# Two products with the same weights made one product of 512 columns, from block 66 of the experts' input on

### What does this kernel compute?

```python
act = jax.nn.gelu(jnp.einsum('thkd,td->thk', u[eid], tb), approximate=False)
return jnp.einsum('thk,thkd->td', g * act, v[eid])
```

### What does the change do?

From block 66 on, the matmuls of high u with high x and of high u with low x are one matmul: the weights are loaded once, the moving columns are both parts (2 x 256), and the sums go to the two halves of a bank. The 16 matmuls of low u with high x are added to the first half as before. ScalarE copies the second half to SBUF (`keep_rest`), VectorE adds the first half to it (`add_rest`), and ScalarE applies the function in place, from SBUF (`wide_gelu`). In ScalarE's order the next block's high part now stands between the copy and the function. In VectorE's order `add_rest` of block m-1 stands ahead of the transposes and hot rows of step m, and that of block 127 ahead of `weigh(0)` and `low_v(0)`. High and low x become one tensor in the same place.

```diff
@@ -342,13 +342,14 @@
             area = tensor(right, "right", "peer_area", [P, AREA])
             gains = nc.alloc_sbuf_tensor_at("gains", [P, 2 * KT], F32, offset=home + 4 * KT * P * 4)
             x2_at = nc.sbuf_top - 2 * KT * T * 4
-            XH, XL = (nc.alloc_sbuf_tensor_at(f"x2_{x}", [P, KT, T], F32R, offset=x2_at + n * KT * T * 4) for n, x in enumerate(("high", "low")))
+            XHL = nc.alloc_sbuf_tensor_at("x2_both", [P, 2, KT, T], F32R, offset=x2_at)
+            XH, XL = XHL[:, 0, :, :], XHL[:, 1, :, :]
             U = nc.alloc_sbuf_tensor_at("u", [P, 2, D_MODEL], F32, offset=home + 2 * KT * P * 4)
             spilled, keys_loaded, moved = up_output_and_queries(nc, G, Z, ODM, MH, ML, hT, area, XH, XL, U, gains, w_up, w_out, w_q, stream)
             left.close()
             tensor(right, "right", "x2_high_and_low", [P, 2, KT, T], F32R)
             assert nc.sbuf_top == x2_at
-            peer(nc, G, area, XH, XL, U, home + 2 * KT * P * 4, spilled, keys_loaded, moved)
+            peer(nc, G, area, XHL, U, home + 2 * KT * P * 4, spilled, keys_loaded, moved)
 
 
 def head_at(place):
@@ -2642,6 +2643,7 @@
 SPREAD_FROM, SPREAD_ACTIVE, SPREAD_SPAN = 67, 10, 14
 TURNS_AHEAD, GATHERS_AHEAD = 2, 4
 THIRD_FROM = 30
+WIDE_FROM = 66
 DOTS = ((64, 130, SLOTS * 3 // 16), (130, 248, SLOTS))
 DOTS_END, SUMS_FROM, SUMS_END = 12, 16, 96
 FOLD_LOADED_AT, FOLDS_AT, HT_PARTS_AT = SUMS_END + 5, (SUMS_END + 8, SUMS_END + 10, SUMS_END + 12), (SUMS_END + 18, SUMS_END + 20, SUMS_END + 22, SUMS_END + 24)
@@ -2685,8 +2687,9 @@
     return range(spread_before(m), spread_before(m + 1))
 
 
-def peer(nc, G, area, XH, XL, U, u_at, spilled, keys_loaded, first_u_loaded):
-
+def peer(nc, G, area, XHL, U, u_at, spilled, keys_loaded, first_u_loaded):
+
+    XH, XL = XHL[:, 0, :, :], XHL[:, 1, :, :]
     A, PS, ident, C, S, O = (G[k] for k in ("A", "PS", "ident", "C", "S", "O"))
     GR = 2 * PEER_HEADS
     PICKS = PEER_HEADS * TOPK
@@ -2736,10 +2739,11 @@
             slot = m % 2 if m < THIRD_FROM else m % 3
             return (U[:, slot, :] if slot < 2 else XROWS).rearrange("p (E d) -> p E d", E=4)
 
+        assert WIDE_FROM >= PICKS_AT[2] + 2
         PXROWS = PS[:, 0:4, :].rearrange("p b n -> p (b n)")
         PIOTA, IXF = PS[:, 7, 0:P], PS[:, 7, P:P + GR * TOPK].rearrange("p (g k) -> p g k", k=TOPK)
         V = [U[:, n, :] for n in range(2)] + [area[:, n * D_MODEL:(n + 1) * D_MODEL] for n in range(2)]
-        xh, xl = (x[:].rearrange("p k t -> p (k t)") for x in (XH, XL))
+        xh, xl = (x.rearrange("p k t -> p (k t)") for x in (XH, XL))
         uh, ul = (x[:].rearrange("p c k e -> p c (k e)") for x in (UH, UL))
         VH = [uh[:, 0, :], uh[:, 1, :], xh[:, 0:D_MODEL], xh[:, D_MODEL:2 * D_MODEL]]
         VL = [ul[:, 0, :], ul[:, 1, :], xl[:, 0:D_MODEL], xl[:, D_MODEL:2 * D_MODEL]]
@@ -2759,8 +2763,8 @@
             "iota_loaded", "key_turned", "keys_ready", "staged", "scored", "scores_ready", "found1", "paired",
             "found2", "steps", "exped", "picks_ready", "picks_turned", "sel_ready", "index_steps", "rows_indexed",
             "second_ready", "first_ready", "placed", "weights_ready", "weights_stored")
-        turned, uT_high, low, hidden_done, gelu_ready, iota_ready, xrows_moved = st.sems(
-            "turned", "uT_high", "uT_low", "hidden_done", "gelu_ready", "iota_ready", "xrows_moved")
+        turned, uT_high, low, hidden_done, gelu_ready, iota_ready, xrows_moved, rest_kept, summed = st.sems(
+            "turned", "uT_high", "uT_low", "hidden_done", "gelu_ready", "iota_ready", "xrows_moved", "rest_kept", "hidden_summed")
         u_loaded = st.sems(*(f"u_loaded{r}" for r in range(4)))
         ge_stored = st.sems(*(f"gelu_stored{r}" for r in range(4)))
         gathered = G["signals"].from_zero(4)
@@ -2881,6 +2885,26 @@
                         last = pe.matmul(out, UL[:, c, k, :], XH[:, k, 0:DENSE], start=False, stop=(k == KT - 1))
                     last.then_inc(hidden_done, 1)
 
+                def wide_hidden(m, between):
+                    c = m % 2
+                    both = PS[:, 4 + c, 0:2 * DENSE].rearrange("p (h t) -> p h t", h=2)
+                    if m - 2 >= WIDE_FROM:
+                        pe.wait_ge(summed, after(m - 2 - WIDE_FROM + 1))
+                    else:
+                        pe.wait_ge(gelu_ready, after(m - 1))
+                    for k in range(KT):
+                        if k % HALF == 0:
+                            pe.wait_ge(uT_high, after(m * 2 + k // HALF + 1))
+                        pe.matmul(both, UH[:, c, k, :], XHL[:, :, k, 0:DENSE], start=(k == 0), stop=False, skip_group_check=True)
+                    for q in between:
+                        spread(q)
+                    for k in range(KT):
+                        if k % HALF == 0:
+                            pe.wait_ge(low, after(m * 2 + k // HALF + 1))
+                        last = pe.matmul(PS[:, 4 + c, 0:DENSE], UL[:, c, k, :], XH[:, k, 0:DENSE], start=False, stop=(k == KT - 1),
+                                         skip_group_check=True)
+                    last.then_inc(hidden_done, 1)
+
                 def hidden_blocks(first, last):
                     assert first % 2 == last % 2 == 0
                     with pe.Fori(first // 2, last // 2) as s:
@@ -2928,7 +2952,10 @@
                 for m in range(PICKS_AT[2], BLOCKS):
                     for q in spread_at(m)[:1]:
                         spread(q)
-                    hidden(m // 2, m % 2, spread_at(m)[1:])
+                    if m < WIDE_FROM:
+                        hidden(m // 2, m % 2, spread_at(m)[1:])
+                    else:
+                        wide_hidden(m, spread_at(m)[1:])
 
                 def bank_product(i, j, b, first=False, last=False):
                     t0, r = DENSE_TILES[i]
@@ -3020,6 +3047,15 @@
                     act.wait_ge(ge_stored[m % 4], after(16 * (m // 4)))
                     act.activation(GE[:, m % 4, :], PS[:, 4 + m % 2, 0:DENSE], ACT.Gelu).then_inc(gelu_ready, 1)
 
+                def keep_rest(m):
+                    act.wait_ge(hidden_done, after(m + 1))
+                    act.wait_ge(ge_stored[m % 4], after(16 * (m // 4)))
+                    act.activation(GE[:, m % 4, :], PS[:, 4 + m % 2, DENSE:2 * DENSE], ACT.Copy).then_inc(rest_kept, 1)
+
+                def wide_gelu(m):
+                    act.wait_ge(summed, after(m - WIDE_FROM + 1))
+                    act.activation(GE[:, m % 4, :], GE[:, m % 4, :], ACT.Gelu).then_inc(gelu_ready, 1)
+
                 def stage(t):
                     act.wait_ge(scored, after(t))
                     if t == 0:
@@ -3067,8 +3103,12 @@
                 keep_scores(0)
                 stage(1)
                 for m in range(BLOCKS):
+                    if m > WIDE_FROM:
+                        keep_rest(m - 1)
                     if m + 1 < BLOCKS:
                         high(m + 1)
+                    if m > WIDE_FROM:
+                        wide_gelu(m - 1)
                     for t in range(3):
                         if m == SCORES_KEPT_AT[t]:
                             keep_scores(t)
@@ -3085,7 +3125,10 @@
                         keep(q)
                     if m == BLOCKS - 1:
                         split_v(0)
-                    gelu(m)
+                    if m < WIDE_FROM:
+                        gelu(m)
+                keep_rest(BLOCKS - 1)
+                wide_gelu(BLOCKS - 1)
 
                 def square_sums(rows, first, n):
                     act.activation(junk[0:n], rows, ACT.Square, accum_out=ss[0:n, first:first + 1]).then_inc(squared, 1)
@@ -3271,7 +3314,13 @@
                     dve.scalar_tensor_tensor(out=ACC, in0=ROWS[:, j % 4, :], scalar=ROW_W[:, g:g + 1], in1=ACC,
                                              op0=ALU.mult, op1=ALU.add).then_inc(used, 1)
 
+                def add_rest(m):
+                    dve.wait_ge(rest_kept, after(m - WIDE_FROM + 1))
+                    dve.tensor_tensor(GE[:, m % 4, :], PS[:, 4 + m % 2, 0:DENSE], GE[:, m % 4, :], ALU.add).then_inc(summed, 1)
+
                 for m in range(sum(PICK_HALVES) // 2 + 1 - TURNS_AHEAD, BLOCKS):
+                    if m > WIDE_FROM:
+                        add_rest(m - 1)
                     if m + TURNS_AHEAD < BLOCKS:
                         half_block()
                     for q in spread_at(m + 1):
@@ -3322,6 +3371,7 @@
                         dve.scalar_tensor_tensor(out=out, in0=row, scalar=rstd[0:r, col], in1=gain[0:r, cols],
                                                  op0=ALU.mult, op1=ALU.mult).then_inc(y_ready, 1)
 
+                add_rest(BLOCKS - 1)
                 weigh(0)
                 low_v(0)
                 low_v(1)
```

### What did one profiled run look like?

The page is one execution under the profiler, slowest core; times in us unless marked ns, Lnnn a source line. Parts: engine busy times, 40 slices in busy tenths (PEclk is TensorE's granted clock), DMA queues, the critical chain, the costliest instruction groups (busy, mean ns, idle before and its releaser), DMA issues.

```text
span 2958.4 us, 51931 instructions
## 1 busy us (share of the span) xinstructions
PE 2906.5 (98%) x20783; PEld 2724.1 (92%) x20783; DVE 1868.5 (63%) x2618; ACT 1237.6 (42%) x1421; POOL 1025.5 (35%) x560
## 2 busy tenths in 40 slices
PE   8999999999999999999999999999999999999998
PEld 7999999888988799999999999999998888888887
DVE  5544444466432456656588998887775677777664
ACT  5332332355543553344444444555454333333332
POOL 0000000145655510032388898777773011111000
PEclk9999999999999999999999999999999999999999
DMA  7755545676797866769688999989999888888773
GB/s 229 228 168 170 166 156 160 199 237 201 208 270 233 234 182 197 239 182 202 139 202 206 259 243 262 273 258 304 304 271 359 295 319 307 322 317 293 250 273 124
DMA packets 460401, 698.37 MB, mean 236 GB/s; under 512 B 29781, under 2 KB 360981, under 8 KB 432702
## 3 DMA queue, kind: packets, MB, share of 16 engines
q1 hardware_dynamic: 400222, 550.97, 60.8%
q10 hardware_dynamic: 50816, 78.38, 9.7%
q0 software_dynamic: 9216, 67.11, 6.1%
HBM read 629.24 MB, written 63.72 MB: 234 GB/s over the span
## 4 chain that ended last, share of the span: by engine, by line
PE 49%; DMA 1%; DVE 1%; issue 0%; ACT 0%; ACTq 0%; DVEq 0%
PE banks L2939 8%; PE banks L2937 8%; PE banks L2938 8%; PE banks L2881 8%; PE banks L2874 8%; PE banks L2875 7%; PE banks L2910 2%; DMA peer_area<-in_peer_u_dram 1%; PE banks L2894 0%; PE banks L2973 0%; DVE peer_keys_T_and_hot_rows L3261 0%; DVE peer_uT L3143 0%; DVE peer_area L3131 0%; ACTq L2781 0%; DVE peer_keys_T_and_hot_rows L3185 0%
## 5 line engine op out<-in xcount | busy, mean ns | idle before, releaser
L2985 POOL TENSOR_TENSOR peer_uT_low<-peer_uT,peer_uT_high 128x1024 fp32r<-128x1024 f32 x256 | 615.7, 2428 | 193.6 <-ACT peer_uT_high L3012 193.1
L1221 POOL TENSOR_TENSOR gate_low<-gate_raw,gate_high 128x512 fp32r<-128x512 f32 x192 | 256.9, 1359 | 757.4 <-ACT gate_high L1174 741.7
L2874 PE MATMUL banks<-x_high,peer_uT_high 128*128 128x256 f32 x2048 | 491.5, 282 | 0.0
L2875 PE MATMUL banks<-x_low,peer_uT_high 128*128 128x256 f32 x2048 | 487.2, 280 | 0.0
L2875 PEld LDWEIGHTS banks<-x_low,peer_uT_high 128*128 128x128 f32 x2048 | 385.2, 188 | 0.0
L2874 PEld LDWEIGHTS banks<-x_high,peer_uT_high 128*128 128x128 f32 x2048 | 384.9, 188 | 0.2
L281 PE MATMUL banks<-x_low,win_high 128*128 128x288 f32 x1200 | 321.9, 296 | 0.0
L280 PE MATMUL banks<-x_high,win_high 128*128 128x288 f32 x1200 | 321.7, 297 | 0.0
L249 ACT ACTIVATE win_high<-win_raw 128x2048 fp32r<-128x2048 f32 x83 | 159.0, 1915 | 336.1 <-DVEq L241 335.5
L3012 ACT ACTIVATE peer_uT_high<-peer_uT 128x1024 fp32r<-128x1024 f32 x256 | 260.2, 1053 | 49.5 <-DVE peer_uT L3143 48.9
L3143 DVE STREAM_TRANSPOSE peer_uT<-u 128x1024 f32<-128x1024 f32 x192 | 234.0, 1230 | 66.3 <-DMA u<-in_peer_u_dram 44.7
(11 more groups left out here) (456 smaller groups left out, 6350.1 us busy)
## 6 DMA issues: line engine op xcount, KB each, us to landing
win_raw<-in_w_in_dram SPq DMA_DIRECT2D x38, 2048.0 KB, 8.1
u<-in_peer_v_dram SPq DMA_DIRECT2D x64, 1024.0 KB, 5.4
peer_area<-in_peer_v_dram SPq DMA_DIRECT2D x64, 1024.0 KB, 5.4
u<-in_peer_u_dram SPq DMA_DIRECT2D x196, 256.0 KB, 5.6
gate_raw<-in_w_in_dram SPq DMA_DIRECT2D x96, 512.0 KB, 6.7
u<-in_peer_u_dram ACTq DMA_DIRECT2D x188, 256.0 KB, 6.4
w_raw<-in_w_up_ret_dram SPq DMA_DIRECT2D x8, 2048.0 KB, 9.2
w_raw<-in_w_out_dram SPq DMA_DIRECT2D x8, 2048.0 KB, 8.7
```

Source lines behind the costliest of these rows:

```text
L1221: pool.tensor_tensor(self.low[:, p % 2, c, :, :], self.raw[:, p % 4, :, c * P:(c + 1) * P], self.high[:, p % 2, c, :, :], ALU.subtract).th ...
L2874: pe.matmul(out, UH[:, c, k, :], XH[:, k, 0:DENSE], start=(k == 0), stop=False)
L2875: pe.matmul(out, UH[:, c, k, :], XL[:, k, 0:DENSE], start=False, stop=False)
L2985: pool.tensor_tensor(UL[:, m % 2, part, :], UT[:, m % 2, part, :], UH[:, m % 2, part, :], ALU.subtract).then_inc(low, 1)
```

### How long did it take before?

| what | value |
|---|---|
| median of 3 runs | 2962.03 us (2961.22 to 2963.83) |
| the profiled execution, its own time | 2960.22 us |
| its span in the trace | 2958.4 us |
| TensorE busy | 2906.5 us, 98% of the span |
| VectorE busy | 1868.5 us, 63% |
| ScalarE busy | 1237.6 us, 42% |
| GpSimd busy | 1025.5 us, 35% |
| blocks in the stretch 1860 to 2240 us (912 matmuls of L2881, 16 for each block) | 57 |
| VectorE busy in that stretch, sum of its groups | 307.5 us of 380, 81% |

### Faster or slower?

The kernel needs nearly the same time, 0.47% more.

The kernel after takes 2977.11 us (median of 6 runs, 2972.0 to 2980.97), the kernel before 2962.93 us (6 runs, 2956.65 to 2965.87). The ratio is 1.0047, 95% interval [1.0035, 1.0059]: slower by 14 us. The profiled execution after took 2979.71 us.

The account below looks back on a forecast made before the run. The prediction took TensorE to set the time where the change acts. Its terms, -8.4 us for matmuls, +5.6 for the end gap and +4 for new waits, summed to +1.2 us: 2963.5 us, range 2956 to 2973.

Parts of the forecast that it names:

- TensorE saves 8.4 us: Blocks from 66 on: each 512-column matmul replacing a pair of 256 saves 0.0085 us, 16 times in 62 blocks.
- A gap of 5.6 us opens at the start of the output phase: After block 127, TensorE idles 5.6 us while copy, addition, weighing and low part of v run, all on the path.
- VectorE gets 0.45 us more in each block: Blocks with hot rows: VectorE's work reaches about 7.0 us against TensorE's 6.8, costing 4 us of new waits, up to 15.
- The strongest way to the other side: VectorE keeps up everywhere, the end gap is partly hidden, kernel ends at 2955 us; faster by over 0.2% had chance 0.09.

### Why the kernel became slower, and what of the prediction held

The change made the kernel 14 us slower (1.0047). The main cause is a round trip that it puts into every block from 66 on: ScalarE copies the second half of the bank, VectorE adds, ScalarE applies the function. Both engines work their queues in order, and each stands in front of work that TensorE needs while it waits for the other. VectorE waited 61 us ahead of the additions, with transpositions and hot rows behind them; ScalarE's function waited for the addition (7 us in all) with the copies of the spread behind it, and stood ahead of them even where it did not wait. Hot rows are the one-hot rows from which TensorE places the weights (the spread), and TensorE goes on only when ScalarE has copied the spread's result out.

With the last two blocks done the old way the kernel took 1.0036 of the time before; with the wide product alone, without copy and addition, 0.9993. The difference, 0.0043 or 12.7 us, is the price of the round trip in 60 blocks. The traces agree: from block 0's function to the first product of the output phase it is 794.0 against 780.2 us, 13.8 us, of which 8.4 are idle time of TensorE ahead of the spread and up to 3.4 are two spells of half clock that the shorter trace does not have.

That it is for the most part the order and not the work was shown from two sides. The kernel with an addition of the same size that waits for nobody, and without the copy, took 0.9995; with copy and wait in place and the addition left out it took 1.0018. With copy, addition and function all kept, but the function moved behind the copies of the spread, it took 1.0016; with the addition also moved behind the first transposition 1.0013, against 1.0055 with the addition alone moved. What the better order leaves, some 6 us above the wide product alone, stays open: ScalarE's 60 additional copies are in it. No kernel that forms the whole sum was faster than the kernel before, in any order tried.

The Trainium skill (TensorE: Matmul & The Clock Gate, section "Architectural detail: the array is 16× 32×32, not 1× 128×128") says that the queues of ScalarE and VectorE are strictly in order; the trace agrees for VectorE, where with the wait alone in place a transposition stood 2.61 us behind a wait for a copy that it did not need.

The prediction said 2963.5 us, 2956 to 2973, and the time was 2977.1. Its steps:

- **TensorE saves 8.4 us, because one start of 512 columns costs 0.2265 us and two of 256 cost 0.235.** Right in kind, too large. The 0.2265 came from the output phase. The new product took 0.2313 us for each of 16, so a block without spread fell from 5.64 to 5.57 us: 0.07 us, 4.3 us over 62 blocks. The wide product alone gave 2.1 us in the whole kernel, within its interval of nothing, and 6.1 us in its trace of the input phase (780.2 against 786.3 us), where TensorE also waited less. The Trainium skill (the same page, section "Wait — 56ns, not 53.3ns?") gives a fixed cost of about 2.5 ns for each matmul beside its columns; by that, as an estimate, a block would save 16 x 2.5 ns = 0.04 us. The measured 0.07 lies between this and the predicted 0.136.
- **A gap of 5.6 us opens at the start of the output phase.** It did, 5.08 us in the trace. Left out was what follows: the granted clock was 0.50 after it, and the next 14 products took 5.97 us instead of 3.17. The trace thus shows 7.9 us there. Doing the last two blocks the old way removed gap and half clock and gave back 3.3 us; in that run's trace 1.4 us were lost to a longer output phase than before and 2.1 us to the blocks ahead, which had one more spell of half clock. The rest is within the uncertainty.
- **VectorE gets 0.45 us more in each block, 7.0 us of work against TensorE's 6.8, and that makes 4 us of new waits, with room up to 15.** This is the step that failed: 12.7 us were measured for the term of 4. It had the right place and named that VectorE may no longer run ahead, but priced it by VectorE's load alone. The load did not matter (0.6 us with the wait taken away), and the waits and what stood behind them did. TensorE's 6.8 us were also too small: two neighbouring blocks with spread took 13.98 us before, 6.99 each, so that by load alone VectorE just kept pace. The sum missed that ScalarE waits as well, and that TensorE waits behind ScalarE: its idle time for ScalarE's copies of the spread went from 1.2 to 6.3 us. With 12.7 in place of 4 the prediction's sum would have been +9.9 us, some 2972 us, just inside the range. The rest of the miss is the product's gain, which the sum had 6.3 us too large, less 2.3 us by which it had the gap too dear (5.6 against 3.3).
- **The strongest way to the other side: VectorE keeps up and the gap is partly hidden, 2955 us.** It did not come about: 5.08 of the predicted 5.6 us stood open, and VectorE, though it had the time for the work, lost it by waiting.

With the measured sizes the sum is -2.1 for the product, +12.7 for the additions and +3.3 for the last two blocks: 13.9 us, by construction of the runs, as each run differs from the next by one part. The traces, a separate measure, give -6.1 + 13.8 + 3.0 us for the same parts up to the output phase and +2.9 us in it, 13.6 us.

### What carries over to other kernels?

Before an operation of a second engine is put into a loop to save a little on the first, write down for each engine in the loop what stands behind each new wait in its queue; it is those waits that are to be priced, and an engine at 80% load took more work here for nothing, as that work waited for nobody. If engine A needs B and B needs A within one step, look for the wait that has a third engine's work behind it and move that one: moving ScalarE's function behind the copies that TensorE needs brought 1.0036 to 1.0016 (the intervals still touch; in the traces the stretch from block 0's function to the output phase fell from 794.0 to 785.5 us), moving VectorE's addition alone brought it to 1.0055. And look at the last trip of such a loop: what the next stage prepares early must not stand behind it.

### What did the runs show of the hardware?

- The start-to-start time of an fp32r matmul of 512 columns was 0.2265 us in the output phase and 0.2313 us where its moving columns are two ranges of 256 in different places, all at a granted clock of 1.00. Whether the two ranges, the weights or the writing into one bank make the difference was not tested.
- An idle time of 5.1 us on TensorE was followed by some 6 us at a granted clock of about half: more than half of the gap's length was lost again (2.8 us) after it.
- A shorter idle time can go with a fall too, and need not: with the last two blocks done the old way TensorE was idle for 1.79 us until 2040.46 us, and the granted clock was 0.66 over 2040 to 2045 us; in the kernel before it was idle for 2.1 us until 2123.45 us, and the clock stayed at 1.00.
- 60 more instructions of 0.39 us on VectorE, which was about 80% busy there, cost 0.6 us, within the uncertainty.
